# The up-projection of the FFN: every fourth weight unit multiplied in full fp32 instead of as a split pair

## Chip, cores and metric

One Trainium2 chip, all 8 cores, one program. Every core computes the output rows of its own 128 tokens (8 of the 64 grid columns, all 16 rows) and shares nothing with the other cores while it runs. The metric is the device time of the slowest core in microseconds (us). The times of the kernel before are 616.08, 613.6 and 611.69 us; their median is 613.6 us.

## What is computed

A transformer block of depth 1 on 1024 tokens of width 1024, all in float32: modulation vectors from `c`, a mixer (a gated convolution and a two-way retention with 4 heads), and then the feed-forward part, which is where the change lies. Cut to it:

```
h = rms_norm(x, norm_ffn_pre) * (1 + mod[4]) + mod[3]      # x: own 128 tokens x 1024
u = conv_along_cols(h @ w_up, conv_w, conv_b)              # w_up: 1024 x 5632, 3 taps along the grid rows
f = (silu(u[..., :2816]) * u[..., 2816:]) @ w_down         # w_down: 2816 x 1024
x = x + mod[5] * rms_norm(f, norm_ffn_post)
```

## The kernel before, in words

**The split.** A matrix product is not made of float32 operands directly. Each operand is cut into a high part, rounded to the type fp32r, and a low part, which is the remainder. `product` (L1299 on) then makes three matmuls with them, high by high (L1302), high activation by low weight and low by high (L1303, L1304: which is which depends on the order of the operands), all into the same PSUM bank. `pe.matmul` on plain float32 operands is also used in a few places, as at L1477, where it multiplies a matrix of ones with `asum`, 512 columns wide.

**Units.** All weights are streamed in units of 128 x 1024 floats (512 KB). A unit goes through four hands:
- SyncE issues its DMA into one of 6 landing buffers `raw` (L392), in the order of the list `RAW`. Before it does, it waits until the low part of the unit six places earlier has been computed, as only then that buffer is free (`used`, L385).
- ScalarE copies it to `w_hi` with rounding (L513), in the order of the units, once it has landed and once TensorE is through with the unit that held the slot before (`BEFORE`).
- VectorE subtracts: `w_lo = raw - w_hi` (L877). Of the up-projection's units every fourth one (3, 7, 11, ...) is subtracted by GpSimd instead (L412, `ON_POOL`).
- TensorE waits for the low part (`ready`) and makes two products of three matmuls each, one for each half of 512 columns.

The split slots (`w_hi`, `w_lo`) are 4 up to the output projection `wo`, and 7 from the up-projection on (`FFN_SLOTS`, `FFN_RING`). The table `AHEAD` says for each step how far ScalarE and VectorE run ahead with splitting: up to the last unit whose slot is free once TensorE has passed the step before. In the up-projection that is 6 units ahead. Near the end of `wo`, ScalarE's look ahead is cut at `up2` and VectorE's at `up1`.

**The up-projection** (`up`, 44 units) runs in 11 blocks of 4 units. A block makes 512 columns of u in one PSUM bank: 8 products, 128 tokens stationary and 512 columns moving. Then, for block b: ScalarE copies the bank to `u_n` (L826) after its step 4b+3, behind every high part that this step asks for; TensorE transposes it in four pieces (`ffn_transposes`, L1325) after the third unit of block b+1; ScalarE makes the middle tap with the bias (L805); VectorE adds the outer taps, 4 + 4 instructions (L1273, L1275); ScalarE takes the silu (L811); GpSimd multiplies the halves twice (`a_raw` L491, `act_hi` L492) and subtracts for `act_lo` (L477). In the order of GpSimd's program, the low part of unit 4(b+2)+3 stands ahead of `act_lo` of block b-1. `FFN_AT` puts taps and silu 3 and 6 steps behind the block.

**The down-projection** (`dn`, 22 units) follows at once, with the same units and slots, and needs `act_hi` and `act_lo` as its stationary operands. Its last three units are ordered so that the first half of the columns ends early (`tail`). Two square sums, a root, and the store of the output end the kernel.

**Ahead of it** stands a serial piece without weights. After the last product of `wo`, ScalarE squares the two halves of the result (L762), VectorE and ScalarE make two RMS norms out of them, TensorE transposes `hn` (L1325), and `h2` is split. Only then the first product of `up0` can start.

Of the kernel before, what the change touches and what calls it, by code (L numbers as in the profile page):

```python
# [17 lines left out]
F32 = mybir.dt.float32  # L18
# [63 lines left out]
RAW_OF = {item: r for r, (kind, item) in enumerate(RAW) if kind == "split"}  # L82
RAW_SLOTS = 6
SLOTS = 4
FFN_SLOTS = 7
LOOK = SLOTS - 1


FFN_RING = tuple(range(SLOTS, FFN_SLOTS)) + tuple((U["up"] + n) % SLOTS for n in range(SLOTS))
SLOT, BEFORE, AHEAD, _holder = [], [], [], {n: U["wo"] - 1 for n in range(SLOTS, FFN_SLOTS)}  # L90
for _s in range(N_SPLIT):
    SLOT.append(_s % SLOTS if _s < U["up"] else FFN_RING[(_s - U["up"]) % FFN_SLOTS])
    BEFORE.append(_holder.get(SLOT[_s], -1))
    _holder[SLOT[_s]] = _s
for _s in range(N_SPLIT):
    _t = _s
    while _t + 1 < N_SPLIT and BEFORE[_t + 1] < _s:
        _t += 1
    AHEAD.append(_t)
# [6 lines left out]
POOL_G = (4, 7)  # L106
POOL_LAG = 6

ON_POOL = {RAW_OF[U["up"] + i] for i in range(4 * FB) if i % 4 == 3} | {RAW_OF[U["g"] + i] for i in POOL_G} | {
    RAW_OF[s] for s in POOL_TOK}  # L110
USED, _done = {}, {"dve": 0, "pool": 0}
for _r in range(len(RAW)):
    _by = "pool" if _r in ON_POOL else "dve"
    _done[_by] += 1
    USED[_r] = (_by, _done[_by])
# [48 lines left out]
def build(nc, io):  # L164
# [128 lines left out]
    for n in range(SLOTS, FFN_SLOTS):  # L293
        w_hi.append(sb(f"w_hi{n}", [P, D], after(), F32R))
        w_lo.append(sb(f"w_lo{n}", [P, D], after(), F32R))
    assert top[0] <= HT + 76 * kb

    x1 = sb("x1", [P, D], AT)
# [13 lines left out]
    def sems(names):  # L312
        return [sem(n) for n in names.split()]

    raw_in = [sem(f"raw_in{n}") for n in range(RAW_SLOTS)]
# [27 lines left out]
    def used(engine, r):  # L343

        by, count = USED[r]
        engine.wait_ge(pool_used if by == "pool" else raw_used, count)

    def num(col):
        return ynum[:, col:col + 1]
# [6 lines left out]
    with nc.Block() as block:  # L356


        @block.sync
        def _(sp):  # L360
            def tokens_in(t):
                sp.dma_start(tok[TOK_SLOT[t]][:, :], io["tokens"][t]).then_inc(tok_in[t], 16)

            sp.dma_start(vec[:, :], io["vecs"]).then_inc(vec_in, 16)
            for k in range(KT):
                sp.dma_start(ada_raw[:, k, :], io["w_ada_a"][k]).then_inc(ada_in[k], 16)
                if k == 1:
                    tokens_in(0)
                if k == 4:
                    sp.dma_start(ident[:, :], io["ident"]).then_inc(ident_in, 16)  # L370
            tokens_in(1)
            for r, (kind, n) in enumerate(RAW):
                if r == 4:
                    sp.dma_start(trig_own[:, :, :], io["trig_own"]).then_inc(own_trig_in, 16)
                if r in TOKENS_AT:
                    t = TOKENS_AT[r]
                    if t == GROUPS[1][0]:
                        sp.wait_ge(ada_done, 1)
                    if t == GROUPS[2][0]:
                        sp.wait_ge(tp_done, KT)  # L380
                    if t == GROUPS[3][0]:
                        sp.wait_ge(tp_done, TP["tok", 1, KT - 1] + 1)
                    tokens_in(t)
                if r >= RAW_SLOTS:
                    used(sp, r - RAW_SLOTS)  # L385
                if kind == "ada":
                    src = io["w_ada_b"][n // KT, n % KT]
                elif STAGE_OF[n][0] == "xn":
                    src = io["tokens"][XN_ORDER[STAGE_OF[n][1]]]
                else:  # L390
                    src = io["w_" + STAGE_OF[n][0]][STAGE_OF[n][1]]
                sp.dma_start(raw[r % RAW_SLOTS][:, :], src).then_inc(raw_in[r % RAW_SLOTS], 16)  # L392
# [11 lines left out]
        def _(pool):  # L404
# [3 lines left out]
            def pool_lo(r):  # L408

                s = RAW[r][1]  # L410
                pool.wait_ge(hi_done, s + 1)
                pool.tensor_tensor(w_lo[SLOT[s]][:, :], raw[r % RAW_SLOTS][:, :], w_hi[SLOT[s]][:, :].bitcast(F32),  # L412
                                   ALU.subtract).then_inc(pool_used, 1)


# [61 lines left out]
                pool.tensor_tensor(act_lo[:, 2 * b:2 * b + 2, :], a_raw[b % 2][:, :, :],  # L477
                                   act_hi[:, 2 * b:2 * b + 2, :].bitcast(F32), ALU.subtract).then_inc(a2_lo_ok, 1)

            pool_lo(RAW_OF[U["up"] + 3])  # L480
            pool_lo(RAW_OF[U["up"] + 7])
            for b in range(FB):
                if b + 2 < FB:
                    pool_lo(RAW_OF[U["up"] + 4 * (b + 2) + 3])
                if b > 0:
                    act_low(b - 1)
                pool.wait_ge(up_s, b + 1)
# [9 lines left out]
        def _(act):  # L497
            next_split = [0]

            def hi_through(last):  # L500

                while next_split[0] <= min(last, N_SPLIT - 1):
                    s = next_split[0]
                    r = RAW_OF[s]
                    name, i = STAGE_OF[s]
                    act.wait_ge(raw_in[r % RAW_SLOTS], 16 * (r // RAW_SLOTS + 1))
                    need(act, w_done, BEFORE[s] + 1)
                    if name == "xn":
                        t = XN_ORDER[i]
                        act.activation(w_hi[SLOT[s]][:, :], raw[r % RAW_SLOTS][:, :], ACT.Copy,  # L510
                                       scale=rinv[:, t:t + 1]).then_inc(hi_done, 1)
                    else:
                        act.activation(w_hi[SLOT[s]][:, :], raw[r % RAW_SLOTS][:, :], ACT.Copy).then_inc(hi_done, 1)  # L513
                    next_split[0] += 1

            squares = [0]
# [322 lines left out]
        def _(dve):  # L839
# [6 lines left out]
            def raw_through(last):  # L846

                while next_raw[0] <= last:
                    r = next_raw[0]
                    kind, n = RAW[r]  # L850
                    src = raw[r % RAW_SLOTS]
                    next_raw[0] += 1
                    if r in ON_POOL:
                        continue
                    if kind == "ada":
                        blk, k = divmod(n, KT)
                        acc = ada_acc[blk % 2]
                        dve.wait_ge(raw_in[r % RAW_SLOTS], 16 * (r // RAW_SLOTS + 1))
# [9 lines left out]
                        dve.sem_inc(raw_used, 1)  # L868
                    else:
                        hi, lo = w_hi[SLOT[n]], w_lo[SLOT[n]]  # L870
                        dve.wait_ge(hi_done, n + 1)
# [426 lines left out]
        def _(pe):  # L1298
# [295 lines left out]
            for b in range(FB):  # L1594
                need(pe, u_ev, b - 1)
                for i in range(4):
                    s = U["up"] + 4 * b + i
                    ready(s)
                    if b == 0:
                        pe.wait_ge(h2_lo_ok, i + 1)  # L1600
                    for r in range(2):
                        k = 2 * i + r
                        done = product(ps[:, b % 2, :], (h2_hi[:, k, :], h2_lo[:, k, :]), weights(s, slice(r * HALF, (r + 1) * HALF)),
                                       k == 0, k == KT - 1)
                    done.then_inc(w_done, 1)
# [113 lines left out]
```

## Time and profile before

| | |
|---|---|
| span of the profiled execution, slowest core (core 3) | 615.7 us |
| its own time | the profile doesn't give it; of the times of the kernel the highest, 616.08 us, lies 0.4 us above the span |
| median of the three times | 613.6 us |
| spans of the 8 cores | 597.1 to 615.7 us |
| TensorE matmul busy | 543.3 us (88%) |
| VectorE busy | 483.0 us (78%) |
| ScalarE busy | 336.9 us (55%) |
| GpSimd busy | 215.6 us (35%) |
| DMA | 136.86 MB, mean 222 GB/s |
| low parts of weights on VectorE (L877) | 170, mean 1392 ns |
| low parts of weights on GpSimd (L412) | 16, mean 2676 ns |
| high parts on ScalarE (L513) | 186, mean 1056 ns |

All of it is from one execution on the slowest core. The stages follow each other almost without overlap on TensorE, so a share of the whole span says little of one stage; stretches of time are asked for below. In a row of the timeline, two matmuls that follow each other overlap in the record: a matmul's duration is longer than the step from its start to the next one's start, and the step is what it costs.

### The profile page before, as it was taken

How to read it: one execution, taken by the hardware profiler on the slowest of the kernel's cores; microseconds unless marked ns; L12 is line 12 of the kernel's file. 1: busy time of each engine (PE TensorE's matmuls, PEld its weight loads, DVE VectorE, ACT ScalarE, POOL GpSimd, SP SyncE). 2: the span in 40 equal slices, each digit the busy share in tenths (PEclk: the TensorE clock that was granted, in tenths of full speed). 3: DMA queues.
4: the chain of work that ended last, by engine and by line, in shares of the span. 5: the costliest groups of instructions: out<-in, count | busy, mean ns of one | idle time of the engine just before them, and what ended most of it. 6: DMA issues, size and time to landing. Idle time of an engine off the chain costs nothing.

```text
span 615.7 us, 7030 instructions; the slowest of 8 cores (597.1 to 615.7 us)
## 1 busy us (share of the span) xinstructions
PE 543.3 (88%) x2428; PEld 418.0 (68%) x2428; DVE 483.0 (78%) x578; ACT 336.9 (55%) x480; POOL 215.6 (35%) x149
## 2 busy tenths in 40 slices
PE   3589999998889989999996999998998588878885
PEld 0066666776668878888885678886776467666654
DVE  3778568799777776968669978669989768989995
ACT  3077637687663220121244654257876759878674
POOL 0000033467715124252435460034000136989720
PEclk9979888888888899999999999999999698999998
DMA  8997973977796662719085763326998587887982
GB/s 264 333 320 212 325 241 116 287 218 234 232 297 206 188 222 62 280 35 302 6 273 172 198 240 102 109 71 250 290 326 285 200 263 261 283 267 251 285 292 91
DMA packets 36690, 136.86 MB, mean 222 GB/s; under 512 B 4080, under 2 KB 4464, under 8 KB 35504
## 3 DMA queue, kind: packets, MB, share of 16 engines
q1 hardware_dynamic: 36288, 134.59, 68.4%
q0 software_dynamic: 368, 1.84, 1.0%
q8 instruction: 19, 0.31, 0.2%
q14 instruction: 15, 0.12, 0.1%
HBM read 135.89 MB, written 0.52 MB: 222 GB/s over the span
## 4 chain that ended last, share of the span: by engine, by line
PE 36%; DVE 25%; DMA 17%; ACT 8%; issue 7%; POOL 4%; SPq 1%; DVEq 0%; ACTq 0%; POOLq 0%
DVE w_lo L877 12%; PE ps L1302 10%; PE ps L1303 10%; PE ps L1304 10%; DMA ada_raw<-w_ada_a 4%; DMA raw<-w_up 3%; PE ps L1449 3%; ACT w_hi L513 3%; DMA raw<-w_dn 3%; DMA raw<-w_ro 2%; DVE ada_acc L865 2%; DMA raw<-w_cx 2%; PE ps L1325 2%; POOL w_lo L412 2%; DMA raw<-w_k 2%
## 5 line engine op out<-in xcount | busy, mean ns | idle before, releaser
L877 DVE TENSOR_TENSOR w_lo<-raw,w_hi 128x1024 fp32r<-128x1024 f32 x170 | 231.3, 1392 | 55.3 <-ACT w_hi L513 54.1
L513 ACT ACTIVATE w_hi<-raw 128x1024 fp32r<-128x1024 f32 x186 | 193.3, 1056 | 137.7 <-PE ps L1304 43.5
L1302 PE MATMUL ps<-w_hi,h_hi 128*128 128x512 f32 x248 | 109.5, 441 | 14.1 <-DVE w_lo L877 6.8
L1303 PE MATMUL ps<-w_lo,h_hi 128*128 128x512 f32 x248 | 103.9, 419 | 0.0
L1304 PE MATMUL ps<-w_hi,h_lo 128*128 128x512 f32 x248 | 103.8, 418 | 0.0
L421 POOL TENSOR_TENSOR h_lo<-aff,h_hi 128x256 fp32r<-128x256 f32 (+2 forms) x32 | 41.4, 1298 | 112.6 <-ACT h_hi L543 112.4
L412 POOL TENSOR_TENSOR w_lo<-raw,w_hi 128x1024 fp32r<-128x1024 f32 x16 | 42.8, 2676 | 79.9 <-ACT w_hi L513 79.9
L1302 PE MATMUL ps<-h_hi,w_hi 128*128 128x512 f32 (+1 forms) x192 | 70.0, 365 | 0.5 <-DVE w_lo L877 0.5
L1302 PEld LDWEIGHTS ps<-w_hi,h_hi 128*128 128x128 f32 x248 | 48.3, 195 | 31.9 <-POOL w_lo L412 8.8
L1303 PE MATMUL ps<-h_lo,w_hi 128*128 128x512 f32 (+1 forms) x192 | 69.9, 364 | 0.0
L1304 PE MATMUL ps<-h_hi,w_lo 128*128 128x512 f32 (+1 forms) x192 | 69.8, 364 | 0.0
L1304 PEld LDWEIGHTS ps<-w_hi,h_lo 128*128 128x128 f32 x248 | 48.3, 195 | 14.3
L1303 PEld LDWEIGHTS ps<-w_lo,h_hi 128*128 128x128 f32 x248 | 48.4, 195 | 11.6
L865 DVE SCALAR_TENSOR_TENSOR ada_acc<-raw,silu_c,ada_acc 128x1024 f32<-128x1024 f32 x28 | 39.9, 1425 | 7.7 <-DVE ada_acc L865 4.0
L1302 PEld LDWEIGHTS ps<-h_hi,w_hi 128*128 128x128 f32 x192 | 37.9, 197 | 6.3 <-issue 0.9
L1303 PEld LDWEIGHTS ps<-h_lo,w_hi 128*128 128x128 f32 x192 | 37.9, 197 | 5.3
L1304 PEld LDWEIGHTS ps<-h_hi,w_lo 128*128 128x128 f32 x192 | 37.9, 197 | 5.2
L447 POOL TENSOR_TENSOR rot_p<-kbuf,trig_k 128x512 f32<-128x512 f32 x8 | 12.7, 1593 | 60.7 <-ACT kbuf L666 49.9
L1361 PE MATMUL ps<-ada_raw,silu_c 128*2 128x512 f32 x32 | 16.7, 654 | 18.1 <-DMA ada_raw<-w_ada_a 18.1
L1302 PE MATMUL ps<-a_hi,w_hi 128*128 128x512 f32 x80 | 31.6, 395 | 0.9 <-ACT z_sum L715 0.9
L1304 PE MATMUL ps<-a_hi,w_lo 128*128 128x512 f32 x80 | 31.1, 389 | 0.0
L1303 PE MATMUL ps<-a_lo,w_hi 128*128 128x512 f32 x80 | 31.1, 389 | 0.0
(226 smaller groups left out, 935.9 us busy)
## 6 DMA issues: line engine op xcount, KB each, us to landing
raw<-w_up SPq DMA_DIRECT2D x44, 512.0 KB, 6.0
raw<-w_ada_b SPq DMA_DIRECT2D x32, 512.0 KB, 7.1
raw<-w_dn SPq DMA_DIRECT2D x22, 512.0 KB, 5.8
ada_raw<-w_ada_a SPq DMA_DIRECT2D x8, 1024.0 KB, 18.0
raw<-w_cx SPq DMA_DIRECT2D x16, 512.0 KB, 8.9
raw<-w_g SPq DMA_DIRECT2D x16, 512.0 KB, 4.8
raw<-w_v SPq DMA_DIRECT2D x16, 512.0 KB, 3.3
raw<-w_ro SPq DMA_DIRECT2D x16, 512.0 KB, 6.5
```

Of the source, the lines that this page charges most:

```text
L412: pool.tensor_tensor(w_lo[SLOT[s]][:, :], raw[r % RAW_SLOTS][:, :], w_hi[SLOT[s]][:, :].bitcast(F32), ALU.subtract).then_inc(pool_used, 1)
L421: pool.tensor_tensor(h_lo[:, k, start:start + width], aff[j % 2][:, 0:width], h_hi[:, k, start:start + width].bitcast(F32), ALU.subtract). ...
L447: pool.tensor_tensor(rot_p[:, :], kbuf[:, 0, cols], trig_k[:, 1, cols], ALU.mult).then_inc(k_mul_p, 1)
L513: act.activation(w_hi[SLOT[s]][:, :], raw[r % RAW_SLOTS][:, :], ACT.Copy).then_inc(hi_done, 1)
L865: done = dve.scalar_tensor_tensor(acc[:, :], src[:, :], silu_c[:, k, 0:1], acc[:, :], ALU.mult, ALU.add)
L877: dve.tensor_tensor(lo[:, :], src[:, :], hi[:, :].bitcast(F32), ALU.subtract).then_inc(raw_used, 1)
L1302: pe.matmul(out, ah, bh, start=first, stop=False)
L1303: pe.matmul(out, ah, bl, start=False, stop=False)
L1304: return pe.matmul(out, al, bh, start=False, stop=last)
L1325: return pe.transpose(out, tile, ident[0:rows, 0:rows])
L1361: done = pe.matmul(ps[0:2, b, :], silu_c[:, k, :], ada_raw[:, k, b * HALF:(b + 1) * HALF], start=(k == 0), stop=(k == KT - 1))
L1449: done = pe.matmul(ps[:, 6 + n % 2, j * P:(j + 1) * P], kbuf[:, m, t * P:(t + 1) * P], q_t[:, 2 * h + m, :], start=(m == 0), stop=(m == 1))
```

## The change

Units 3, 7, ..., 43 of the up-projection (11 of 44, the set `NATIVE`) are no longer split. They land in two buffers of their own, `nat0` and `nat1`, and TensorE multiplies `h2` and the landed weights as plain float32, one `pe.matmul` in place of the three of `product`. With it:
- The number of split slots of the FFN goes from 7 to 6, and only the split units take turns in them; the two new buffers stand where one slot's `w_hi` and `w_lo` stood.
- The 6 landing buffers serve only the units that are split. A split unit's DMA waits for the low part of the split unit six earlier. The DMA of a native unit waits until TensorE is through with the native unit before the last one (eight units earlier). The DMA of `up3` also waits until `ro` is done on TensorE.
- GpSimd makes no low parts in the FFN; ScalarE makes no high parts of the 11 units; VectorE's list of low parts is as before.
- TensorE waits for the landing of a native unit itself.
- `BEFORE` and `AHEAD` come out differently: in the up-projection, steps 4b+3 look 8 units ahead, and the high part of unit 4b+6 now stands ahead of the copy `u_n` of block b-1; before, that of 4b+5 was the last one there. In the down-projection the look ahead is 5 units instead of 6. At step `wo4` the look ahead ends at `up1` instead of `up2`.

```diff
-FFN_SLOTS = 7
+FFN_SLOTS = 6
+NAT_SLOTS = 2
...
+NATIVE = {U["up"] + i for i in range(4 * FB) if i % 4 == 3}
...
 for _s in range(N_SPLIT):
-    SLOT.append(_s % SLOTS if _s < U["up"] else FFN_RING[(_s - U["up"]) % FFN_SLOTS])
+    if _s in NATIVE:
+        SLOT.append(None)
+        BEFORE.append(-1)
+        continue
+    SLOT.append(_s % SLOTS if _s < U["up"] else FFN_RING[_ring % FFN_SLOTS])
+    _ring += _s >= U["up"]
...
-ON_POOL = {RAW_OF[U["up"] + i] for i in range(4 * FB) if i % 4 == 3} | {RAW_OF[U["g"] + i] for i in POOL_G} | {
-    RAW_OF[s] for s in POOL_TOK}
+ON_POOL = {RAW_OF[U["g"] + i] for i in POOL_G} | {RAW_OF[s] for s in POOL_TOK}
+HOME, LANDED, HELD, _was, _n, _m = [], [], [], {}, 0, 0
+for _kind, _s in RAW:
+    if _kind == "split" and _s in NATIVE:
+        HOME.append(RAW_SLOTS + _m % NAT_SLOTS)
+        _m += 1
+    else:
+        HOME.append(_n % RAW_SLOTS)
+        _n += 1
+    HELD.append(_was.get(HOME[-1]))
+    _was[HOME[-1]] = len(HOME) - 1
+    LANDED.append(HOME.count(HOME[-1]))
 USED, _done = {}, {"dve": 0, "pool": 0}
 for _r in range(len(RAW)):
+    if RAW[_r][0] == "split" and RAW[_r][1] in NATIVE:
+        USED[_r] = ("pe", RAW[_r][1] + 1)
+        continue
...
-                if r >= RAW_SLOTS:
-                    used(sp, r - RAW_SLOTS)
+                if kind == "split" and n == U["up"] + 3:
+                    sp.wait_ge(w_done, U["wo"])
+                if HELD[r] is not None:
+                    used(sp, HELD[r])
...
-            pool_lo(RAW_OF[U["up"] + 3])
-            pool_lo(RAW_OF[U["up"] + 7])
             for b in range(FB):
-                if b + 2 < FB:
-                    pool_lo(RAW_OF[U["up"] + 4 * (b + 2) + 3])
                 if b > 0:
                     act_low(b - 1)
...
                     s = next_split[0]
+                    if s in NATIVE:
+                        next_split[0] += 1
+                        continue
...
-                    ready(s)
+                    n = RAW_OF[s]
+                    if s in NATIVE:
+                        pe.wait_ge(raw_in[HOME[n]], 16 * LANDED[n])
+                    else:
+                        ready(s)
...
+                        if s in NATIVE:
+                            done = pe.matmul(ps[:, b % 2, :], h2[:, k, :], raw[HOME[n]][:, r * HALF:(r + 1) * HALF],
+                                             start=(k == 0), stop=(k == KT - 1))
+                            continue
```

## Rows read from the trace of the kernel before

**Rows 1.** Windows from `up0` to TensorE's end: length, busy us of each engine, clock, DMA.
```profile
487.64:499.92 12.28, 12.28 (x43) 9.70 (x44) 12.01 (x11) 9.42 (x13) 5.32 (x2) 0.78 0.51 139
499.92:509.42 9.50, 6.06 (x30) 4.76 (x28) 4.18 (x8) 5.00 (x9) 2.40 (x1) 1.00 0.98 332
509.42:577.68 68.26, 57.93 (x253) 44.94 (x253) 62.85 (x99) 57.26 (x92) 60.47 (x35) 0.97 0.82 269
577.68:609.23 31.55, 28.65 (x118) 21.05 (x118) 27.02 (x34) 18.97 (x24) 8.69 (x7) 1.00 0.73 230
```

**Rows 2.** Windows of single blocks, third set of transposes to fourth; sum of eight blocks.
```profile
516.98:523.49 6.51, 6.19 (x29) 4.92 (x28) 6.41 (x12) 6.40 (x11) 6.51 (x5) 1.00 0.73 263
...
sum 60.70, PE 50.37 PEld 38.85 DVE 56.84 ACT 49.73 POOL 56.55; mean PE 6.30 PEld 4.86 DVE 7.10 ACT 6.22 POOL 7.07
```

**Rows 3.** Timeline of VectorE, one block (start, duration, instruction, count).
```profile
529.58 1.08 DVE L1273 SCALAR_TENSOR_TENSOR u_y<-ps,vec,u_y 128x120 f32<-128x120 f32 x4
530.76 1.09 DVE L1275 SCALAR_TENSOR_TENSOR u_y<-ps,vec,u_y 128x120 f32<-128x120 f32 x4
531.77 5.26 DVE L877 TENSOR_TENSOR w_lo<-raw,w_hi 128x1024 fp32r<-128x1024 f32 x3
```

**Rows 4.** Timeline of GpSimd, same block; `a_raw`, `act_hi` follow with 1.72 each.
```profile
530.22 2.37 POOL L412 TENSOR_TENSOR w_lo<-raw,w_hi 128x1024 fp32r<-128x1024 f32 x1
532.54 1.73 POOL L477 TENSOR_TENSOR act_lo<-a_raw,act_hi 128x256 fp32r<-128x256 f32 x1
```

**Rows 5.** Low parts at 490-497 and 601-606 us (min/median/max ns); GpSimd beside idle VectorE.
```profile
L877 DVE TENSOR_TENSOR w_lo<-raw,w_hi x2: 3052/3242/3433, 490.6 to 493.6; 128x1024 fp32r<-128x1024 f32 x2
...
L877 DVE TENSOR_TENSOR w_lo<-raw,w_hi x4: 1226/1226/1227, 601.1 to 604.9; 128x1024 fp32r<-128x1024 f32 x4
...
551.59 0.74 POOL L491 TENSOR_TENSOR a_raw<-u_y 128x256 f32<-128x256 f32 x1 [2.57 <-ACT u_y L811]
```

**Rows 6.** Waits of TensorE, 487.6 to 577.7 us (total us, times, longest).
```profile
PE ps L1325 <- ACT u_n L826: 8.7, 6, 3.4
PE ps L1302 <- POOL w_lo L412: 5.1, 7, 1.2
```

**Rows 7.** TensorE: two split matmuls in a row; the plain float32 one.
```profile
352.33 0.39 PE L1302 MATMUL ps<-w_hi,h_hi 128*128 128x512 f32 x1
352.55 0.39 PE L1303 MATMUL ps<-w_lo,h_hi 128*128 128x512 f32 x1
...
L1477 PE MATMUL ps<-asum,ones_r x4: 591/592/592, 353.0 to 354.3; 128*128 128x512 f32 x4
```

**Rows 8.** Timeline of ScalarE around the end of `wo`.
```profile
476.82 1.06 ACT L513 ACTIVATE w_hi<-raw 128x1024 fp32r<-128x1024 f32 x1 [1.59 <-DMA raw<-w_up]
478.60 1.06 ACT L513 ACTIVATE w_hi<-raw 128x1024 fp32r<-128x1024 f32 x1 [0.72 <-DMA raw<-w_up]
479.56 0.58 ACT L762 ACTIVATE junk<-ps 128x512 f32<-128x512 f32 x1
```

**Rows 9.** Timeline of TensorE: the last matmul of `wo`.
```profile
478.59 0.39 PE L1304 MATMUL ps<-w_hi,m_lo 128*128 128x512 f32 x1
```

**Rows 10.** Windows: a stretch of `ro` in which the DMA engines are always busy.
```profile
440.00:470.00 30.00, 26.79 (x122) 20.99 (x121) 26.52 (x28) 21.35 (x27) 0.00 (x0) 1.00 0.99 334
```

**Rows 11.** Four DMAs issued together and ScalarE's use of the fourth, twice.
```profile
525.25 3.08 SPq L392 DMA_DIRECT2D raw<-w_up  x4
533.83 1.06 ACT L513 ACTIVATE w_hi<-raw 128x1024 fp32r<-128x1024 f32 x1 [0.25 <-DMA raw<-w_up]
...
539.99 3.10 SPq L392 DMA_DIRECT2D raw<-w_up  x4
551.42 1.05 ACT L513 ACTIVATE w_hi<-raw 128x1024 fp32r<-128x1024 f32 x1
```

**Rows 12.** Waits of the DMA queue, 440 to 612 us.
```profile
SPq L392 <- POOL w_lo L412: 42.4, 10, 5.9
```

**Rows 13.** Window of an earlier stage with the lower granted clock.
```profile
100.00:200.00 100.00, 93.64 (x390) 72.34 (x389) 82.50 (x96) 66.91 (x105) 53.42 (x36) 0.81 0.77 234
```

More of the change, by code:

```diff
@@ L84 @@
 SLOTS = 4
-FFN_SLOTS = 7
+FFN_SLOTS = 6
+NAT_SLOTS = 2
 LOOK = SLOTS - 1
 FFN_RING = tuple(range(SLOTS, FFN_SLOTS)) + tuple((U["up"] + n) % SLOTS for n in range(SLOTS))
+NATIVE = {U["up"] + i for i in range(4 * FB) if i % 4 == 3}
 SLOT, BEFORE, AHEAD, _holder = [], [], [], {n: U["wo"] - 1 for n in range(SLOTS, FFN_SLOTS)}
+_ring = 0
 for _s in range(N_SPLIT):
-    SLOT.append(_s % SLOTS if _s < U["up"] else FFN_RING[(_s - U["up"]) % FFN_SLOTS])
+    if _s in NATIVE:
[4 more added lines that the diff above has]
+    _ring += _s >= U["up"]
     BEFORE.append(_holder.get(SLOT[_s], -1))
     _holder[SLOT[_s]] = _s
+HI_N = [sum(1 for _t in range(_s + 1) if _t not in NATIVE) for _s in range(N_SPLIT)]
 for _s in range(N_SPLIT):
@@ L295, in build @@
         w_lo.append(sb(f"w_lo{n}", [P, D], after(), F32R))
+    for n in range(NAT_SLOTS):
+        raw.append(sb(f"nat{n}", [P, D], after()))
     assert top[0] <= HT + 76 * kb
@@ L313, in sems @@
         return [sem(n) for n in names.split()]
-    raw_in = [sem(f"raw_in{n}") for n in range(RAW_SLOTS)]
+    raw_in = [sem(f"raw_in{n}") for n in range(RAW_SLOTS + NAT_SLOTS)]
     raw_used, pool_used, hi_done, w_done = sems("raw_used pool_used hi_done w_done")
@@ L345, in used @@
         by, count = USED[r]
-        engine.wait_ge(pool_used if by == "pool" else raw_used, count)
+        engine.wait_ge({"pool": pool_used, "dve": raw_used, "pe": w_done}[by], count)
     def num(col):
@@ L391, in _ @@
                     src = io["w_" + STAGE_OF[n][0]][STAGE_OF[n][1]]
-                sp.dma_start(raw[r % RAW_SLOTS][:, :], src).then_inc(raw_in[r % RAW_SLOTS], 16)
+                sp.dma_start(raw[HOME[r]][:, :], src).then_inc(raw_in[HOME[r]], 16)
                 if kind == "split" and n == U["v"]:
@@ L410, in pool_lo @@
                 s = RAW[r][1]
-                pool.wait_ge(hi_done, s + 1)
-                pool.tensor_tensor(w_lo[SLOT[s]][:, :], raw[r % RAW_SLOTS][:, :], w_hi[SLOT[s]][:, :].bitcast(F32),
+                pool.wait_ge(hi_done, HI_N[s])
+                pool.tensor_tensor(w_lo[SLOT[s]][:, :], raw[HOME[r]][:, :], w_hi[SLOT[s]][:, :].bitcast(F32),
                                    ALU.subtract).then_inc(pool_used, 1)
@@ L503, in hi_through @@
                     s = next_split[0]
+                    if s in NATIVE:
+                        next_split[0] += 1
+                        continue
                     r = RAW_OF[s]
                     name, i = STAGE_OF[s]
-                    act.wait_ge(raw_in[r % RAW_SLOTS], 16 * (r // RAW_SLOTS + 1))
+                    act.wait_ge(raw_in[HOME[r]], 16 * LANDED[r])
                     need(act, w_done, BEFORE[s] + 1)
@@ L509, in hi_through @@
                         t = XN_ORDER[i]
-                        act.activation(w_hi[SLOT[s]][:, :], raw[r % RAW_SLOTS][:, :], ACT.Copy,
+                        act.activation(w_hi[SLOT[s]][:, :], raw[HOME[r]][:, :], ACT.Copy,
                                        scale=rinv[:, t:t + 1]).then_inc(hi_done, 1)
                     else:
-                        act.activation(w_hi[SLOT[s]][:, :], raw[r % RAW_SLOTS][:, :], ACT.Copy).then_inc(hi_done, 1)
+                        act.activation(w_hi[SLOT[s]][:, :], raw[HOME[r]][:, :], ACT.Copy).then_inc(hi_done, 1)
                     next_split[0] += 1
@@ L850, in raw_through @@
                     kind, n = RAW[r]
-                    src = raw[r % RAW_SLOTS]
+                    src = raw[HOME[r]]
                     next_raw[0] += 1
-                    if r in ON_POOL:
+                    if r in ON_POOL or kind == "split" and n in NATIVE:
                         continue
@@ L857, in raw_through @@
                         acc = ada_acc[blk % 2]
-                        dve.wait_ge(raw_in[r % RAW_SLOTS], 16 * (r // RAW_SLOTS + 1))
+                        dve.wait_ge(raw_in[HOME[r]], 16 * LANDED[r])
                         need(dve, ada_mul, n)
@@ L870, in raw_through @@
                         hi, lo = w_hi[SLOT[n]], w_lo[SLOT[n]]
-                        dve.wait_ge(hi_done, n + 1)
+                        dve.wait_ge(hi_done, HI_N[n])
                         if STAGE_OF[n][0] == "xn":
```

## The prediction

> **What bounds the kernel now.** I read the page first, then the windows, the timelines by engine, and the waits. Only the stretch from `up0` on, and the serial piece just ahead of it, can move: nothing else in the program is changed. It has four parts [rows 1]: `up0` to the first transposes 12.28 us (TensorE busy throughout, granted clock 0.78), to the second 9.50 us with only 6.06 busy, nine block periods in 68.26 us (7.58 each), and 31.55 us of down-projection to TensorE's end.
>
> In the nine periods TensorE isn't the limit: its busy time is 6.30 per block (mean of eight), against 7.10 on VectorE, 7.07 on GpSimd, 6.22 on ScalarE [rows 2]. VectorE's block is taps 1.08 + 1.09 and three low parts in 5.26, nearly back to back [rows 3]: 7.38 from 529.58 to the next. GpSimd's is 2.37 + 1.73 + two of 1.72, 7.37 round, also without a gap [rows 4]. Both are full because they block each other. A low part takes 1.23 when GpSimd is idle, but 3.05 and 3.43 beside GpSimd's own low part [rows 5], and 5.26 / 3 = 1.75 in the block: 0.53 more each, three times. A GpSimd product takes 0.74 alone and 1.72 beside low parts. So one waits out the other's instruction.
>
> The late low part of GpSimd is what is felt: TensorE waits 5.1 us for it [rows 6], and the DMA queue 42.4 us [rows 12], as the landing buffer comes free late. So DMAs go out in fours, and the engines run at 269 GB/s in the nine periods [rows 1], where a full queue gets 334 [rows 10]. The other wait of TensorE, 8.7 us for `u_n` (3.4 of it once, in the 9.50) [rows 6], is the same matter one step on: ScalarE's copy stands behind high parts that wait for landings.
>
> **The change, part by part.**
>
> *TensorE.* A split matmul costs its step, 0.22 to 0.23 [rows 7]; a unit has six: 1.36. A plain float32 matmul is two records each: the two of L1477 give four, with three steps in 1.3 us, 0.43 each. So a product is 0.87 and a native unit 1.73: +0.37 for each of 11, on TensorE, which is on or near the path. Its lower bound is this step; its upper bound is the records' full duration, 2 x 2 x 0.59 = 2.37 a unit, should two different weight loads not hide as well as L1477's equal ones. I take 1.73, as the matmuls follow each other in the same way. The fastest block, 6.51 with 6.19 busy [rows 2], is then 6.19 + 0.37 = 6.56: TensorE's floor of a period.
>
> *GpSimd.* It loses 2.37 of 7.37 and waits for silu instead. No bound any more.
>
> *VectorE.* Its list is as long as before: 3 x 1.23 + 2.17 = 5.86, plus 0.53 for each GpSimd instruction that falls on a low part and not on the taps, which read PSUM and were not stretched. With 0 to 3 such: 5.86 to 7.45. GpSimd's three small instructions now run in one go after silu. ScalarE gives silu, a high part, then the four middle taps, and only then VectorE's taps start; so most of the burst meets low parts. I take two: 6.9.
>
> The Trainium skill, "SBUF — State Buffer", section "SBUF: two separate sides", has this as a rule: VectorE with two SBUF inputs and GpSimd share a port pair, held for a whole instruction, and the other fully blocks. Rows 5 agree. By the rule, three instructions a block still collide, and the sum would be the first rival's.
>
> *ScalarE.* One high part of 1.06 less per block; it has slack.
>
> *DMA.* A period can't be shorter than 4 x 524288 bytes at 334 GB/s: 6.28. Freed of GpSimd, the queue flows better; but native unit 4b+3 is now issued only when TensorE is through with 4b-5, with 4b+4 to 4b+6 queued behind it in SyncE, and `u_n` of b-1 stands behind the high part of 4b+6. That loop: from the end of 4b-5 TensorE has three units, transposes, a native unit, three units: 4.08 + 0.6 + 1.73 + 4.08 = 10.5, plus its stall S twice. The other way: four DMAs to the fourth landing, a high part 1.06 and the copy 0.58. The fourth high part began 8.6 us after the first issue in the quick case [rows 11]: 10.2, so S is 0. In the slow case it began after 11.4, which makes 13.1 and S 1.3. Mostly quick: no more than the 6.9 of VectorE.
>
> *The SyncE wait for `ro` at `up3`* costs nothing: `up2`'s DMA ahead of it in the queue needs the low part of `wo4`, whose slot came free only after `wo0`. Two more landing buffers mean two more units landed while the serial piece runs.
>
> *The serial piece.* At `wo4`, ScalarE no longer makes the high part of `up2`. In the trace that waits for the landing until 478.60, and the first square starts at 479.56 behind it [rows 8], though its half had ended before and the last matmul of `wo` ends at 478.98 [rows 9]. The second square then can start at about 479.05 and not 480.1, and root, norm and transposes hang on it: -1.0 us (bounds 0 and -1.1). The high part comes back as first of the FFN, where GpSimd's collisions of 3.05 and 3.43 are gone.
>
> *The sum*, against the profiled execution (span 615.7; its time about 616.1):
> - serial piece: -1.0
> - `up0` to the first transposes: +0.4, one native unit
> - to the second: the 6.06 of work + 0.37 + a stall of 1.0, as landings come some 2 us earlier, instead of 3.44: 9.5 to 7.4, -2.1
> - nine periods at 6.9: 68.26 to 62.1, -6.2; about 1 us of it is cold time (granted clock 0.97), which the shorter stall avoids
> - down-projection: same work, one slot less (look ahead of 5 units is 6.8 us of TensorE against some 2.5 us for a split), fewer collisions at its start: -0.5 (bounds +1 and -3)
>
> Together -9.4: 606.7 for this execution. Its median is 2.5 us lower, and I suppose that a part of that is a milder stall and less cold time, so that there is less to win: -7.3 from 613.6 makes **606.3**. (1% is about what a measurement can tell from no change: 607.5 to 619.7.)
>
> **The rivals.**
>
> *Contention stays* (chance 0.18). GpSimd's three instructions keep hitting three low parts, or taps wait behind VectorE's longer look ahead, and the period stays at 7.4. For it: 1.72 each in every block now [rows 4]. Against it: 2.17 of 7.4 are taps, and a_raw ran at 0.74 when it met none. Then ten periods win only the stalls, some 2 us, with the serial 1.0 and less the native units of the ends: about 611.
>
> *The landing gate, slower* (0.14). Before, the DMA queue hung on low parts, which run up to 7 units ahead of TensorE; now every fourth DMA hangs on TensorE itself, so a TensorE stall holds the stream, which makes the next stall. Place: native unit's DMA in SyncE, what is queued behind it, `u_n`. Price: S = 1.3 as above in each block makes 6.56 + 1.3 = 7.9; ten periods are 79 against 75.7 at the median's supposed pace, +3.3, and the poorly fed down-projection +1: about 617. It decides once S passes 1.0, that is when the fourth landing comes later than about 10.9 us after the release. For it: 11.4 happened [rows 11], and DMA would run at 6.28 / 6.9 = 91% of its best. Against: the queue rests less, two buffers are added.
>
> *The clock* (0.06). In an earlier stage, from 100 to 200 us, the granted clock was 0.81 on average, with TensorE at work nearly all the time [rows 13]; in the nine periods it was 0.97 [rows 1]. If denser work brings the FFN to 0.81, a period is 6.56 / 0.81 = 8.1: +5.5 in ten, and the down-projection's 28.65 busy grows by up to 6.7: about 623. Against it: the stretch of rows 10 ran at 1.00, and so did the down-projection. [...]
>
> *The change doesn't do what it says* (0.02): if the plain matmul took the 2.37 a unit, the period would be 7.2 and the time 609; it is inside the forecast's range.
>
> **How the numbers follow.** The forecast has 0.60: period 6.6 to 7.2, down-projection 0 to -3, that is 602 to 610. The range must also take in the still contention and the lower half of the gate, and at the other end a period at the floor of 6.6 with a freer down-projection, 6.9 - 6.6 = 0.3 in ten periods and 3 us: 600. So **600 to 616**. Faster by over 1%: most of the forecast (0.52) and a little of the contention: 0.55. Within 1%: the rest of it, contention and the milder gate: 0.34. Slower: the hard gate and the clock: 0.11.
>
> **What would show it.** Right if: L1477-like records, 4 per native unit, 0.43 apart; VectorE's low parts at a mean under 1.6 in the blocks; blocks of 6.6 to 7.2; no wait of TensorE for GpSimd; the first square of `wo` before 478.6 in like position; DMA over 290 GB/s in the nine periods. Wrong if: the low parts stay at 1.75 (contention); SyncE's longest waits are for TensorE and TensorE's for `u_n` or for landings, each over 1 us (gate); granted clock 0.81 in the FFN; or the down-projection takes more than 33 us, because the DMAs, and not VectorE, then end last.

## The result

The changed kernel takes 612.8 us (median of 20 runs, 609.3 to 628.4) against 613.9 us before (20 runs, 611.7 to 640.5). The ratio is 0.9955, 95% interval 0.9935 to 0.9975: 2.8 us less (1.5 to 4.0). It is faster, but by 0.45% where 1.2% was forecast; 1% was called about what a measurement can tell from no change, and in that sense it is "within 1%". The median lies inside the range of 600 to 616, in its upper part. In some executions of either kernel the cores of a die show a lower granted clock and the time is some per cent longer (640.5 and 628.4 are such), and the ratios go by the others.

A single slowest core is a poor witness for a change this small, so here is one table over all cores. Each entry is the mean of the eight cores of one profiled execution, worked out from starts in the timeline of TensorE (us): the serial piece (last matmul of `wo` to first of `up0`), `up0` to the first transposes of `u_n`, first to second, the mean of the nine periods that follow, the down-projection (eleventh transposes to the last matmul), the mean wait for `u_n` ahead of the transposes (eight blocks), and VectorE's mean low part in the middle blocks.

| kernel | serial | to 1st | to 2nd | period | down | stall | low part |
|---|---|---|---|---|---|---|---|
| before | 8.68 | 12.27 | 8.07 | 7.47 | 31.16 | 0.75 | 1.67 |
| after | 7.41 | 11.98 | 7.55 | 7.19 | 30.77 | 0.71 | 1.35 |

The serial piece gives 1.3 us, the two stretches after it 0.3 and 0.5, the nine periods 9 x 0.28 = 2.5, the down-projection 0.4: 5.0 together. That is 2 us more than the timed ratio says. The table comes from one execution of each, and these two took 616.08 and 610.65 us, 5.4 apart: the one before was slower than its median of 613.9 and the one after quicker than its 612.8. So some of the table's gain belongs to this pair of executions; which of the stages it is in stays open.

The same windows as in [rows 1], of the slowest core (core 3, span 608.9): length, busy us of TensorE, its weight loads, VectorE, ScalarE and GpSimd, granted clock, DMA share, GB/s.

```profile
483.12:494.92 11.80, 11.80 (x41) 8.86 (x42) 9.56 (x12) 8.27 (x12) 0.00 (x0) 0.84 0.46 160
494.92:503.72 8.80, 6.43 (x28) 4.39 (x26) 3.78 (x7) 4.95 (x8) 0.00 (x0) 1.00 0.99 318
503.72:569.85 66.13, 59.73 (x235) 41.11 (x236) 54.60 (x99) 48.86 (x83) 34.72 (x27) 0.97 0.86 286
569.85:602.36 32.51, 28.99 (x119) 20.80 (x117) 26.77 (x33) 18.23 (x23) 8.94 (x6) 1.00 0.65 208
```

Read the third row: in 66.13 us VectorE is busy 54.60 and GpSimd 34.72, where [rows 1] had 62.85 and 60.47 in 68.26. The pair that was full is not full any more. Yet the stretch is only 2.1 us shorter, and no engine is full: TensorE has 6.4 us of idle time, VectorE 11.5. The sum of eight single blocks, as in [rows 2]:

```profile
sum 58.12, PE 51.72 PEld 35.70 DVE 48.49 ACT 42.33 POOL 31.67; mean PE 6.47 PEld 4.46 DVE 6.06 ACT 5.29 POOL 3.96
```

VectorE's block, to be held against [rows 3], in the timeline (start, duration, instruction, count, and in brackets the idle time before it and what ended it):

```profile
527.36 1.22 DVE L902 TENSOR_TENSOR w_lo<-raw,w_hi 128x1024 fp32r<-128x1024 f32 x1
529.59 2.90 DVE L902 TENSOR_TENSOR w_lo<-raw,w_hi 128x1024 fp32r<-128x1024 f32 x2 [1.02 <-ACT w_hi L538]
532.42 1.08 DVE L1298 SCALAR_TENSOR_TENSOR u_y<-ps,vec,u_y 128x120 f32<-128x120 f32 x4
```

One low part takes 1.22, the next two 2.90 together, and VectorE waits for ScalarE in between. So the stretching is 0.44 us a block (2.90 less 2 x 1.23), where it was 1.57 (5.26 less 3 x 1.23). What TensorE waits for between 483 and 570 us, and what the DMA queue waits for from 440 us on (total us, times, longest), now reads:

```profile
PE ps L1350 <- ACT u_n L851: 8.8, 8, 2.4
```
```profile
SPq L418 <- DVE w_lo L902: 70.8, 46, 11.1
SPq L418 <- PE ps L1633: 46.3, 9, 8.6
```

The 5.1 us for GpSimd's low part of [rows 6] are gone, the wait for `u_n` is still there (8.8 us, 1.1 a block on this core), and in place of the queue's 42.4 us for GpSimd [rows 12] stand 46.3 us for L1633, the native matmul. That is the landing gate of the forecast, 9 times, 5.1 us each: a wait was exchanged for another one.

One turn of the loop, in the timelines of SyncE, ScalarE and TensorE:

```profile
521.29 0.33 SPq L418 DMA_DIRECT2D nat<-w_up  x1
521.66 1.37 SPq L418 DMA_DIRECT2D raw<-w_up  x3
...
528.50 1.06 ACT L538 ACTIVATE w_hi<-raw 128x1024 fp32r<-128x1024 f32 x1 [2.08 <-DMA raw<-w_up]
529.46 0.40 ACT L836 ACTIVATE u_y<-u_y 128x256 f32<-128x256 f32 x1
529.77 1.05 ACT L538 ACTIVATE w_hi<-raw 128x1024 fp32r<-128x1024 f32 x1
530.72 1.48 ACT L830 ACTIVATE u_y<-ps,vec 128x128 f32<-128x128 f32 x4
532.08 1.06 ACT L538 ACTIVATE w_hi<-raw 128x1024 fp32r<-128x1024 f32 x1
533.03 0.60 ACT L851 ACTIVATE u_n<-ps 128x512 f32<-128x512 f32 x1
...
533.68 0.66 PE L1350 MATMUL ps<-ident,u_n 128*128 128x128 f32 x4 [0.73 <-ACT u_n L851]
```

TensorE ends native unit `up19` and releases the buffer; SyncE issues `up27` at 521.29 and `up28` to `up30` right behind. ScalarE idles 2.08 us for `up28`, then has six things to do one after the other, the last of them the copy that TensorE stands waiting for. The transposes start at 533.68, 12.39 us after the release, and TensorE has stalled 0.73 before them. As the mean over seven blocks on each of eight cores: 6.48 us from the native unit's issue to the landing of the split unit behind it, 5.53 from there to the end of the copy, 12.18 in all to the transposes.

The price of a native unit is as forecast. Its four records, of 0.59 each, take 1.88 together, so their starts are 0.43 apart:

```profile
526.97 1.88 PE L1633 MATMUL ps<-nat,h 128*128 128x512 f32 x4
```

And the serial piece, the end of `wo` on ScalarE and TensorE, to be held against [rows 8, 9]:

```profile
470.28 2.99 ACT L538 ACTIVATE w_hi<-raw 128x1024 fp32r<-128x1024 f32 x3 [0.30 <-PE ps L1329]
473.75 0.60 ACT L787 ACTIVATE junk<-ps 128x512 f32<-128x512 f32 x1 [0.48 <-PE ps L1329]
...
475.32 0.39 PE L1329 MATMUL ps<-w_hi,m_lo 128*128 128x512 f32 x1
```

The first square starts 1.96 us before the last matmul of `wo` ends at 475.71; in [rows 8, 9] it started 0.58 us after it.

### The profile page after: what moved, and what is told of

Read it like the earlier page. It is cut to its first block, busy times and chain, and to the rows that moved or that the text cites. A ratio compares the mean times of both kernels' runs of the same rounds, so it can differ in the third digit from the quotient of the medians.

```text
span 608.9 us, 6953 instructions; the slowest of 8 cores (592.8 to 608.9 us)
## 1 busy us (share of the span) xinstructions
PE 531.4 (87%) x2406; PEld 400.6 (66%) x2406; DVE 471.7 (77%) x578; ACT 325.5 (53%) x469; POOL 183.7 (30%) x138
## 4 chain that ended last, share of the span: by engine, by line
PE 38%; DVE 23%; DMA 19%; ACT 9%; issue 7%; POOL 2%; SPq 2%; DVEq 0%; ACTq 0%
DVE w_lo L902 10%; PE ps L1327 10%; PE ps L1328 10%; PE ps L1329 10%; DMA raw<-w_up 5%; DMA ada_raw<-w_ada_a 4%; PE ps L1474 3%; ACT w_hi L538 3%; DMA raw<-w_dn 3%; PE ps L1350 2%; DVE ada_acc L890 2%; DMA raw<-w_cx 2%; DMA raw<-w_k 2%; DMA raw<-w_gb 1%; PE ps L1633 1%
## 5 line engine op out<-in xcount | busy, mean ns | idle before, releaser
L902 DVE TENSOR_TENSOR w_lo<-raw,w_hi 128x1024 fp32r<-128x1024 f32 x170 | 220.9, 1326 | 59.5 <-ACT w_hi L538 58.4
L538 ACT ACTIVATE w_hi<-raw 128x1024 fp32r<-128x1024 f32 x175 | 181.9, 1055 | 135.5 <-DMA raw<-w_k 42.3
L1327 PE MATMUL ps<-w_hi,h_hi 128*128 128x512 f32 x226 | 98.7, 437 | 10.2 <-DVE w_lo L902 7.2
L1328 PE MATMUL ps<-w_lo,h_hi 128*128 128x512 f32 x226 | 90.6, 401 | 0.0
L1329 PE MATMUL ps<-w_hi,h_lo 128*128 128x512 f32 x226 | 90.0, 398 | 0.0
L1328 PE MATMUL ps<-h_lo,w_hi 128*128 128x512 f32 (+1 forms) x192 | 68.0, 354 | 0.0
L1327 PEld LDWEIGHTS ps<-w_hi,h_hi 128*128 128x128 f32 x226 | 41.2, 182 | 27.6 <-DVE w_lo L902 9.4
L513 POOL TENSOR_TENSOR a_raw<-u_y 128x256 f32<-128x256 f32 x11 | 14.9, 1356 | 121.2 <-ACT u_y L836 121.2
L1329 PEld LDWEIGHTS ps<-w_hi,h_lo 128*128 128x128 f32 x226 | 41.1, 182 | 12.5
L1328 PEld LDWEIGHTS ps<-w_lo,h_hi 128*128 128x128 f32 x226 | 41.2, 182 | 12.3 <-issue 2.4
L1327 PE MATMUL ps<-a_hi,w_hi 128*128 128x512 f32 x80 | 31.6, 395 | 0.9 <-ACT z_sum L740 0.9
```

The source lines that it names most:

```text
L513: pool.tensor_tensor(a_raw[b % 2][:, :, :], u1, u2, ALU.mult).then_inc(up_a, 1)
L538: act.activation(w_hi[SLOT[s]][:, :], raw[HOME[r]][:, :], ACT.Copy).then_inc(hi_done, 1)
L902: dve.tensor_tensor(lo[:, :], src[:, :], hi[:, :].bitcast(F32), ALU.subtract).then_inc(raw_used, 1)
L1327: pe.matmul(out, ah, bh, start=first, stop=False)
L1328: pe.matmul(out, ah, bl, start=False, stop=False)
L1329: return pe.matmul(out, al, bh, start=False, stop=last)
```

## The experiments

Theory after the result: the pair VectorE and GpSimd bound the blocks before; the change frees it, and at once the release of the native landing buffers by TensorE, through SyncE's order and ScalarE's order, becomes the bound. Rivals: DMA bandwidth, ScalarE's order alone, or that GpSimd never was the bound. All ratios are to the kernel before, on the same chip in the same job; there it took 618 to 620 us (medians). Each row of stages is the mean of the eight cores of one execution. The granted clock of the down-projection was 1.00 on every core in all of them but `nat4_port`, which is treated below.

| kernel | serial | to 1st | to 2nd | period | down | stall | low part | ratio, 95% interval |
|---|---|---|---|---|---|---|---|---|
| serial_only | 7.79 | 12.59 | 7.64 | 7.46 | 30.42 | 0.61 | 1.67 | 1.0009 (0.9974 to 1.0044) |
| nat4 | 7.74 | 12.14 | 6.41 | 6.53 | 32.27 | 0.13 | 1.57 | 0.9816 (0.9766 to 0.9866) |
| nat3 | 7.33 | 12.29 | 6.28 | 6.39 | 31.62 | 0.05 | 1.54 | one time, 606.9 us |
| late_native | 7.44 | 12.36 | 6.30 | 6.48 | 31.61 | 0.10 | 1.56 | 0.9861 (0.9801 to 0.9921) |
| copy_first | 7.43 | 12.26 | 6.30 | 7.17 | 31.59 | 0.74 | 1.38 | 0.9938 (0.9891 to 0.9985) |
| nat4_port | 7.51 | 12.06 | 6.30 | 6.97 | 34.06 | 0.45 | 1.77 | 0.9947 (0.9900 to 0.9994) |
| nat4_double | 7.80 | 13.89 | 7.99 | 7.99 | 27.01 | 0.00 | 1.32 | one time, 619.8 us |
| late7 | 8.43 | 12.59 | 6.65 | 6.47 | 30.00 | 0.10 | 1.54 | 0.9837 (0.9783 to 0.9890) |
| nat3_slots7 | 7.53 | 12.92 | 6.88 | 6.50 | 29.62 | 0.11 | 1.54 | 0.9834 (0.9766 to 0.9901) |

### Four native buffers: the gate taken away

```diff
-NAT_SLOTS = 2
+NAT_SLOTS = 4
...
-    for n in range(NAT_SLOTS):
+    for n in range(2):
         raw.append(sb(f"nat{n}", [P, D], after()))
...
+    for n in range(2, NAT_SLOTS):
+        raw.append(sb(f"nat{n}", [P, D], KR + 4 * kb * (n - 2)))
```

> The changed kernel with four landing buffers for the native units instead of two, so that a native DMA waits for TensorE's unit sixteen back and no longer eight back. Theory (the landing gate: SyncE holds 4b+3 and the three DMAs behind it until TensorE is through with 4b-5, and this, with ScalarE's queue, makes the stall of 0.7 us a block before the transposes): SyncE no longer waits for the native matmul, the stall goes, the period falls from 7.2 to 6.6 us, and the time by about 5 us against the changed kernel, ratio to before 0.987. Rival 1 (DMA bandwidth is the bound of the period): 7.2 stays, DMA share near 1. Rival 2 (ScalarE's order alone): the stall stays, period 7.1 to 7.2.

Measured: period 6.53, stall 0.13, ratio 0.9816. The DMA queue's waits on core 3, from 440 us on, and a window of its blocks:

```profile
SPq L420 <- DVE w_lo L904: 118.7, 70, 10.9
SPq L420 <- PE ps L1635: 0.3, 1, 0.3
```
```profile
505.00:565.00 60.00, 59.45 (x246) 42.49 (x245) 58.04 (x100) 49.16 (x86) 35.71 (x26) 1.00 0.94 316
```

The wait for the native matmul (here L1635) fell from 46.3 us to 0.3, and TensorE is busy in 59.45 of 60 us. The gain that was forecast (606.3 of 613.6, 0.988) was there all the time, behind the gate. DMA runs at 316 GB/s, a share of 0.94, and VectorE is busy in 58.04 us of the 60. Its timeline on the same core has no gap:

```profile
522.53 4.57 DVE L904 TENSOR_TENSOR w_lo<-raw,w_hi 128x1024 fp32r<-128x1024 f32 x3
527.03 1.08 DVE L1300 SCALAR_TENSOR_TENSOR u_y<-ps,vec,u_y 128x120 f32<-128x120 f32 x4
528.21 1.09 DVE L1302 SCALAR_TENSOR_TENSOR u_y<-ps,vec,u_y 128x120 f32<-128x120 f32 x4
529.22 4.58 DVE L904 TENSOR_TENSOR w_lo<-raw,w_hi 128x1024 fp32r<-128x1024 f32 x3
```

That is a round of 6.69 us, against a period of 6.44 on this core: TensorE runs ahead of VectorE by using up units that are already split. So with the gate open three engines are close to full, and VectorE, whose low parts are stretched again (1.57 for 1.35), is the one that falls behind.

### Three buffers

The same edit with `NAT_SLOTS = 3`.

> The changed kernel with three native landing buffers: a native DMA waits for TensorE's unit twelve back. Theory (gate): release comes one block, some 6.5 us, earlier, more than the stall of 0.7 and the slack it needs, so the period is as with four, 6.5 us. Rival (more buffers just mean more DMA in flight, gain in proportion): halfway, about 6.85 us.

Measured: period 6.39, stall 0.05. The gain in the period isn't in proportion to buffers; it is there in full once the release comes one block earlier. The time, 606.9 us, is a single one.

### The same two buffers, the DMA three places later

```diff
+for _i in range(3, 4 * FB, 4):
+    _at = RAW.index(("split", U["up"] + _i))
+    RAW.insert(_at + 3, RAW.pop(_at))
```

(with VectorE's `lo_through` passing over native units)

> The changed kernel with each native unit's DMA issued three places later, behind those of the three split units that follow it; two native buffers as in the change. Split units, which still have to pass ScalarE and VectorE, are then held by the release of the native unit one block earlier. Theory (landing gate): the first split unit of a block lands some 5 us earlier relative to TensorE, stall gone or below 0.3 us, period 6.6 to 6.8, ratio to before 0.988. Rival (bandwidth): period stays at 7.2. What could spoil it: the native units themselves land late and TensorE waits for them by name.

Measured: period 6.48, stall 0.10, ratio 0.9861. No memory was added. The native unit needs no splitting and can land late, and three split units no longer stand behind its release: in the mean of the blocks, the first split unit of the next block has landed 3.3 us after the issue of the native DMA, not 6.5. SyncE still waits for the native matmul, 6.1 us in all on the slowest core where it was 46.3. So the loop was made by two things together, a late release and split units queued behind it. More buffers take away the first, the new order the second, and either opens the gate. TensorE's wait for the landing of a native unit, the possible spoiler, didn't show.

### The copy ahead of one high part

```diff
-                for i in range(4):
+                for i in range(3):
                     ffn_step(U["up"] + 4 * b + i)
                 act.wait_ge(w_done, U["up"] + 4 * b + 4)
                 need(act, u_t, b - 1)
                 act.activation(u_n[b % 2][:, :], ps[:, b % 2, :], ACT.Copy).then_inc(u_ev, 1)
+                ffn_step(U["up"] + 4 * b + 3)
```

> The changed kernel with ScalarE's copy u_n of a block ahead of its high part of unit 4b+10 and not behind it (the place that the change's table gave it). Theory (loop: release of 4b+3 by TensorE, 7.0 us to the landing of 4b+4, then on ScalarE high part, silu, high part, middle taps, high part, copy, 5.3 us, against 10.5 us of TensorE work plus twice the stall): taking 1.06 us out of the loop takes half of it off the stall and off the period: 7.2 to 6.7, ratio to before 0.988. Rival (the stall comes from landings alone): stall and period stay within 0.1 us.

Measured: period 7.17, stall 0.74. My theory's number fell here. The copy did come out of the loop as meant: from landing to the end of the copy it is 4.60 us and no longer 5.53, 0.93 less. But the landing came 0.56 later after the release, 7.04 and not 6.48, so that the loop got only 0.26 shorter (11.92 from 12.18). In a window of core 3 the DMA share is 0.95:

```profile
505.00:565.00 60.00, 54.02 (x220) 37.70 (x218) 50.03 (x91) 44.68 (x79) 28.92 (x23) 1.00 0.95 296
```

The time of a landing isn't a constant of the loop. Why it took back so much wasn't tried; that the queue's releases come closer together here is a guess. The 1.2 us between the first and the second transposes (7.55 to 6.30) were won.

### GpSimd's load put back, gate open

```diff
                 if b > 0:
+                    need(pool, load_ok, b - 1)
+                    pool.tensor_tensor(m_n[:, :], hn[:, :], x1[:, :], ALU.subtract).then_inc(load_ok, 1)
                     act_low(b - 1)
```

> The kernel with four native landing buffers (gate open, period 6.53 us as mean of the cores), plus one GpSimd subtraction of 128x1024 floats a block (hn minus x1 into the unused m_n, result used by nobody) where the low part of the native unit stood before. Theory (what held the kernel before at 7.4 to 7.5 us a block was the pair VectorE and GpSimd, each waiting out the other's instructions): the low parts of VectorE go from a mean of 1.57 to about 1.7 us, the period to 7.2 to 7.4 us, and most of the gain over before is gone, ratio 0.995 or above. Rival (before was held by the same DMA queueing as after, and GpSimd only looked full): the period stays at 6.5 to 6.7 us, ratio 0.982 to 0.986.

Measured: period 6.97, down-projection 34.06 (nat4 32.27), ratio 0.9947. GpSimd on core 3, and VectorE's low parts on the slowest core (min/median/max ns):

```profile
519.26 2.38 POOL L511 TENSOR_TENSOR m_n<-hn,x 128x1024 f32<-128x1024 f32 x1
521.59 1.72 POOL L505 TENSOR_TENSOR act_lo<-a_raw,act_hi 128x256 fp32r<-128x256 f32 x1
523.27 1.72 POOL L517 TENSOR_TENSOR a_raw<-u_y 128x256 f32<-128x256 f32 x1
524.95 1.72 POOL L518 TENSOR_TENSOR act_hi<-u_y 128x256 fp32r<-128x256 f32 x1
526.63 2.36 POOL L511 TENSOR_TENSOR m_n<-hn,x 128x1024 f32<-128x1024 f32 x1
```
```profile
L906 DVE TENSOR_TENSOR w_lo<-raw,w_hi x24: 1216/1753/1907, 502.0 to 558.9; 128x1024 fp32r<-128x1024 f32 x24
```

An instruction whose result nobody reads brings back the round of [rows 4] to the hundredth: 7.37 us from 519.26 to 526.63, without a gap. (The four durations add up to 7.54, as the records overlap by some hundredths; the starts count.) VectorE's round is the same again: on this core its three low parts take 5.26 from 520.82 on, and the next three start at 528.19. With it goes 1.3% of the 1.8% of time that `nat4` gained, but less than half of the period's gain (0.44 of 0.94).

The period is 6.97 and not 7.37, since TensorE doesn't wait for GpSimd here and runs ahead of both by 0.4 us a block. The down-projection pays: TensorE waits there for VectorE's low parts 4.4 us in the mean of the cores (2.8 in `nat4`), and never for GpSimd. Not all of its 34.06 is that, as four cores had a granted clock of 0.95 in it; the four at 1.00 took 33.66, 1.4 us more than `nat4`. So the two engines do hold each other to the round of 7.37, as forecast, and this costs most of the time won. My 7.2 to 7.4 wasn't met, and the last 0.5 us up to the 7.47 of the kernel before isn't shown by a run of its own. TensorE's waits for GpSimd's low part there, 0.37 us a block in the mean of the cores, would be the larger part of it.

### The native product made twice

```diff
                         if s in NATIVE:
+                            pe.matmul(ps[:, b % 2, :], h2[:, k, :], raw[HOME[n]][:, r * HALF:(r + 1) * HALF], start=False, stop=False)
                             done = pe.matmul(
```

> Four native buffers, and each native product made twice on TensorE (the sum then holds it twice): one more unit's price in each of 11 blocks and nothing else. Theory (with the gate open TensorE is at its floor, and a native unit costs 1.73 us): the period goes from 6.53 to 8.0 us (6.29 + 1.73), the whole to about +16 us. Rival (the period of 6.5 is DMA's, TensorE has room): less than 8.0 by the room that there is.

This kernel's result is not the block's, as its sum holds the native products twice. Measured: period 7.99, against 6.29 + 1.73 = 8.02, and no stall at all. The shortest single periods of any core are 6.25 in `nat4` and 7.98 here, 1.73 apart. A window of the slowest core:

```profile
505.00:565.00 60.00, 60.00 (x224) 39.15 (x223) 45.97 (x86) 42.65 (x71) 26.22 (x21) 1.00 0.87 290
```

So a native unit is worth 1.73 us on TensorE, and the single periods of 6.25 to 6.29 are TensorE's floor. (The added product has the stationary operand of the one behind it; the two products of a native unit have different ones, and their records are 0.43 apart all the same.) The price over a split unit, 0.37, is real but small beside what it frees.

### The serial piece alone, and by accident

```diff
-                hi_through(min(AHEAD[U["wo"] + i], U["up"] + LOOK - 1))
+                hi_through(min(AHEAD[U["wo"] + i], U["up"] + LOOK - 2))
```
(in the kernel before)

> The kernel before with one part of the change alone: at step wo4 ScalarE's look ahead ends at up1, so the high part of up2 no longer stands ahead of the squares. Theory (this is what shortened the serial piece, 8.68 us to 7.41 us as mean of the cores from the last matmul of wo to the first of up0): the piece is 7.4 us here too, all else as before, and the time falls by 1.2 us, to a ratio of 0.998. Rival (the piece got shorter because more units had landed or because GpSimd no longer runs its low parts): it stays at 8.4 to 8.7 us and the ratio is 1.000.

Measured: 7.79 in the mean, 7.40 to 7.43 on five of the cores and 8.06 to 8.63 on three; ratio 1.0009, whose interval holds both the 0.998 and the 1.000. On the five cores at 7.4 the cut of the look ahead gives all of the change's gain, so the high part of `up2` is what cost it; on a core where `up1` lands late, its own high part takes the place. In time it can't be told. A run meant for something else says it again: `late7` has seven slots, so that the table goes back to `up2`, and its serial piece went back to 8.43 (7.44 with six slots). ScalarE there, core 0:

```profile
463.75 1.06 ACT L541 ACTIVATE w_hi<-raw 128x1024 fp32r<-128x1024 f32 x1 [1.71 <-DMA raw<-w_up]
464.96 1.06 ACT L541 ACTIVATE w_hi<-raw 128x1024 fp32r<-128x1024 f32 x1 [0.15 <-DMA raw<-w_up]
465.93 0.58 ACT L790 ACTIVATE junk<-ps 128x512 f32<-128x512 f32 x1
```

### Seven slots, and all of it together

```diff
-FFN_SLOTS = 6
+FFN_SLOTS = 7
...
     for n in range(NAT_SLOTS):
-        raw.append(sb(f"nat{n}", [P, D], after()))
+        raw.append(sb(f"nat{n}", [P, D], KR + 4 * kb * n))
```
(`late7`, with the DMA three places later. `nat3_slots7` has seven slots too, but three native buffers, the DMA in the order of the change, and ScalarE's look ahead cut at `up1` as in `serial_only`.)

> The native DMA three places later, as before with two native buffers, which now stand in memory that the mixer no longer needs, and the seventh split slot back (look ahead 7 to 8 units in the up-projection, 6 in the down-projection). Theory (period at TensorE's and the DMA's floor of 6.3 to 6.5, down-projection bound by VectorE's list of low parts and not by slots): period 6.5, down-projection 31.6 as with six slots, ratio 0.984 to 0.988. Rival (the sixth slot is what made the down-projection 1 us longer with the gate open): down-projection 30.5, ratio below 0.984.

> What the runs point to, put together: three native landing buffers (gate open) in memory that the mixer no longer needs, so that the seventh split slot is back, and ScalarE's look ahead at wo4 still cut at up1 (with seven slots the table would take it to up2 again, and the run with seven slots had its serial piece back at 8.4 us). Theory, from the parts: serial piece 7.4 to 7.8, period 6.4 to 6.5, down-projection 30 us with seven slots against 31.6 to 32.3 with six and the gate open; ratio to before 0.980. Rival (the down-projection's 30.0 was not the slots but the DMA order of that run): down-projection 31.6 to 32, ratio 0.983.

Measured: the down-projection is 30.0 with seven slots in the one and 29.6 in the other, against 31.6 to 32.3 with six and the gate open. So the rival won in `late7`, and `nat3_slots7` shows that it was the slot and not that run's DMA order: a slot less costs some 2 us there once the gate is open. The ratios, 0.9837 and 0.9834, don't stand out from `nat4`'s 0.9816, as the intervals overlap; the 0.980 expected of all of it together isn't what the median shows. In `nat3_slots7` the two stretches up to the second transposes are 1.2 us longer than in `nat4` (19.8 for 18.6), which takes back half of what the slot gives; why stays open. All three beat the kernel before by 10 to 11 us. Held against the changed kernel's 0.9955, from another job, they are 7 to 9 us ahead of it.

## Why the prediction was off, step by step

**The bound before** (VectorE and GpSimd block each other): held as a mechanism; `nat4_port` brings the round of 7.37 back on both engines, though not the whole period.

**TensorE's price** of a native unit, 1.73: held (L1633's records, `nat4_double`). TensorE's floor of a period, 6.56, was 0.27 too high: it is 6.29. I had built it on the fastest block of core 3, 6.51, which has a wait in it. Core 5 of the same execution had a period of 5.93, and 5.93 + 0.37 is 6.30.

**VectorE**: two stretched low parts a block were forecast, 2 x 0.53; 3 x (1.35 - 1.23) = 0.36 says one at most. VectorE idles between low parts in the changed kernel, and was no bound there, so the 6.9 that I took from it wasn't what set the period. Once the gate is open the forecast of VectorE comes true: 3 x (1.57 - 1.23) = 1.02, two stretched low parts, and a round of 6.69 without a gap.

**The nine periods: the step that failed.** 68.26 to 62.1, -6.2, was the largest term; the mean over the cores is -2.5. Two things were wrong in it. First, the release loop. I had the mechanism, its place and its queue, but costed it as the fourth landing, one high part and one copy, 10.2 us, and so S = 0. The trace shows 12.18. In the mean of the same blocks the fourth landing comes 9.48 us after the release and not 8.6, and its high part starts only at 10.45: the silu, two more high parts and the four middle taps stand ahead of it in ScalarE's order. With 12.2 for 10.2, my own equation, 10.5 + 2S, gives S = 0.85; measured 0.71. Second, I took 7.58 for the period before, from the slowest core; the eight cores' mean is 7.47. TensorE's floor and the stall make 6.29 + 0.71 = 7.00, and the 0.19 left to 7.19 isn't traced.

**The rivals.** The landing gate (0.14) is what happened, but in a mild form that I had only as a bad case with S = 1.3 and a slower kernel. Its deciding point, S over 1.0, wasn't reached, so the sign was right and most of the gain went to it. The signs set down for it did show on the slowest core: SyncE's waits for TensorE 5.1 us each, TensorE's for `u_n` 1.1 each, and DMA at 286 GB/s, not over 290. Other signs that were meant to show the forecast right, low parts under 1.6 and no wait for GpSimd, came true beside them. Contention of the old size didn't stay, and the granted clock in the nine periods was 0.97 on the slowest core, as before.

**Serial piece**: -1.0 forecast, -1.3 measured in the profile, the same cause. **`up0` to the first transposes**: +0.4 forecast, -0.3 measured. Before, it took 12.24 to 12.32 on all eight cores, whatever their granted clock (0.77 to 0.88), with VectorE busy in 12.01 of 12.28 [rows 1]; after, it follows the clock, from 11.39 at 0.87 to 12.83 at 0.77. So TensorE's work wasn't the limit before, on the cores with the higher clock at least, and the price of a native unit didn't simply add. **To the second**: -2.1 forecast, from core 3's stretch of 9.50 with a stall of 3.4, where only core 5 came near (8.88) and the other six had 7.2 to 8.0; the mean of the cores gave -0.5. **Down-projection**: -0.5 forecast, -0.4 measured; the lost slot, bounded at +1, costs some 2 us as soon as the gate is open.

## What to carry to other kernels

When a buffer's release moves from an engine that runs ahead to the one that runs last, cost the loop back to that engine with every instruction that stands in order on each engine of it, not only those that touch the buffer, and ask what is queued behind the wait. A transfer whose release comes late and whose use needs no preparation belongs behind the ones that do: moving it three places was worth as much as doubling its buffers. Take stage times as a mean over all cores before sizing a small gain; the slowest core's own stalls are not the kernel's. And look, after opening a gate, for an engine without a gap whose round is longer than the period: the stage behind it pays.

## What was not expected of the hardware

The landing time behind a release isn't a constant: with 0.93 us taken out of the loop on ScalarE, landings came 0.56 us later after the issue (7.04 against 6.48), at a DMA share of 0.95. And a GpSimd instruction that nobody waits for cost 0.44 us a block (6.97 against 6.53) and 1.4 us in the stage after it (33.66 on the cores at full granted clock, against 32.27), where TensorE waited for VectorE and never for GpSimd.
